# Weights laid out in order of use, another order of loads, the residual read straight from PSUM, and the queries of the expert stage spread over units 0 to 2

## What was changed

The weights are stored in the order in which the kernel loads them, so that a load reads one long run for each partition; the queries and keys of a head of attention come in one load instead of two or three. x is loaded before the modulation's weights, and ctx behind them; the first modulation product stands ahead of the transposes of x, and ctx is scaled and transposed later. After the output projection ScalarE squares each half-tile straight from PSUM, VectorE scales it by `row_ga` from PSUM, and the residual becomes one operation a tile, as does the last step of `f`. The matmuls of `mix`, the transposes of `f`, the queries, the scores and the parts of `topk` take other places in the lists of units 0 to 3. The semaphore increments with which ScalarE opens the retention stage stand ahead of its work on u.

```diff
+TOPKS = [(((), (), (), ())), (((), (), ((3, 0), (3, 1)), ((3, 2), (3, 3)))), (((), (), (), ((4, 0), (4, 1)))),
+         ((((4, 2), (4, 3)), ((5, 0), (5, 1)), ((5, 2),), ((5, 3),)))]
+TOPKS += [tuple(((n + 2, g),) for g in range(4)) for n in range(4, UNITS - 2)] + [((),) * 6] * 2
...
+def pieces(w, starts, width):
+    return np.stack([w[:, :, c:c + width].reshape(P, -1) for c in starts])
...
+    def packed(w, *index):
+        lead = w
+        for i in index[:-1]:
+            lead = lead[i]
+        last = index[-1]
+        if isinstance(last, int):
+            return lead[last].rearrange("p (k n) -> p k n", k=KT)
+        return lead[bass.ds(last, 1)].rearrange("o p (k n) -> p (o k) n", k=KT)
...
         load(small_t[:, :], small, "ld_small")
         load(rowsT[0:NROWS, :], rows, "ld_rows")
         load(x_in[:, 0:NT, :], x_v, "ld_x")
+        for n in range(4):
+            load(WC[n], packed(w_mod1, n), f"w_mod1_{n}")
+            if n == 1:
+                load(dec, decays.partition_broadcast(P), "ld_dec")
+                load(lamb, lam.partition_broadcast(P), "ld_lam")
         load(x_in[:, NT:NTA, :], ctx_v, "ld_ctx")
-        load(dec, decays.partition_broadcast(P), "ld_dec")
-        load(lamb, lam.partition_broadcast(P), "ld_lam")
-        for n in range(4):
-            load(WC[n], w_mod_v[:, :, n * C1:(n + 1) * C1], f"w_mod1_{n}")
...
         def ret_load(h, j):
-            for dst, base, width in (((0, RQ0, RDK), (RDK, RK0, RDK)), ((0, RV0, RDV),), ((0, RG0, RDV),))[j]:
-                load(slots[j][0][:, :, dst:dst + width], w_in_v[:, :, bass.ds(h * width + base, width)], f"ret_w_{j}")
+            load(slots[j][0], packed(w_ret, j, h), f"ret_w_{j}")
         def diff_load(h, b):
-            for j, base in enumerate((DQ0, DK0, DV0)):
-                load(d_raw[b][:, :, j * P:(j + 1) * P], w_in_v[:, :, bass.ds(h * P + base, P)], f"diff_w_{b}")
+            load(d_raw[b], packed(w_diff, h), f"diff_w_{b}")
         def mod_load(h, j):
-            load(mod_w, w_mod_v[:, :, bass.ds(h * C1 + 4 * C1 + j * G1, G1)], "mod_w")
+            load(mod_w, packed(w_mod2, j, h), "mod_w")
...
         load(x1, x_v, "ld_x2")
         for b in range(2):
             sp.wait_ge(s("br_proj"), 4 * (7 + b))
-            load(WC[b], br_v[2][:, :, b * C1:(b + 1) * C1], f"out_w_{b}")
-        load(wq_t, w_q_v[:, :, 0:PDK], "ld_wq")
-        load(keys_t, keys[0].rearrange("a k d -> k a d"), "ld_wq")
+            load(WC[b], packed(w_out, b), f"out_w_{b}")
+        load(wq_t, packed(w_q, 0), "ld_wq")
+        load(keys_t, keys[0].rearrange("k (a d) -> k a d", a=2), "ld_wq")
         with sp.Fori(0, PH - 1) as h:
             sp.wait_ge(s("q_proj"), 2 * h + 2 * NT)
-            load(wq_t, w_q_v[:, :, bass.ds(h * PDK + PDK, PDK)], "ld_wq")
-            load(keys_t, keys[bass.ds(h + 1, 1)].rearrange("o a k d -> k (o a) d"), "ld_wq")
+            load(wq_t, packed(w_q, h + 1), "ld_wq")
+            load(keys_t, keys[bass.ds(h + 1, 1)].rearrange("o k (a d) -> k (o a) d", a=2), "ld_wq")
...
-            vector_product(ps[:, 6 + n % 2, :], slice(0, C1), lambda k: WC[n][:, k, :]).then_inc(s("mod1_used"), 1)
-            if n >= 1:
-                turn_mod1(n - 1)
+        pe.wait_ge(s("ld_small"), 16)
+        pe.wait_ge(s("ld_rows"), 16)
+        pe.transpose(ps[:, 4, 0:NROWS], rowsT[0:NROWS, :], small_t[0:NROWS, 0:NROWS]).then_inc(s("rows_turned"), 1)
+        pe.wait_ge(s("csil_ready"), 1)
+        mod1(0)
+        for t in range(NT):
+            turn_x(t)
+        for n in range(1, 4):
+            if n >= 2:
+                pe.wait_ge(s("mod1_row"), n - 1)
+            mod1(n)
+            turn_mod1(n - 1)
         turn_mod1(3)
+        for t in range(NT, NTA):
+            turn_x(t)
         with pe.Fori(0, RH // 2) as i:
...
-        def mix(i):
+        def mix(i, first=0, end=KT):
             t, n = MIX[i]
-            if i >= 2:
-                pe.wait_ge(s("mix_out"), i - 1)
-            else:
+            if first == 0 and i >= 2:
+                pe.wait_ge(s("mix_scaled"), i - 1)
+            elif first == 0:
                 pe.wait_ge(s(f"out_w_{n}"), 16)
-            product(ps[:, 4 + i % 2, :], lambda k: mT[:, k, t * P:(t + 1) * P],
-                    lambda k: WC[n][:, k, :]).then_inc(s("mix"), 1)
+            for k in range(first, end):
+                last = pe.matmul(ps[:, 4 + i % 2, :], mT[:, k, t * P:(t + 1) * P], WC[n][:, k, :],
+                                 start=(k == 0), stop=(k == KT - 1))
+            if end == KT:
+                last.then_inc(s("mix"), 1)
         pe.wait_ge(s("m_copied"), NT)
-        for i in range(3):
-            mix(i)
+        mix(0)
+        mix(1)
         keys_of(0, 6)
-        queries_of_tile(0)
-        for i in range(3, 6):
-            mix(i)
-        queries_of_tile(1)
-        mix(6)
+        mix(2, 0, 6)
+        turn_f(0)
+        mix(2, 6)
+        tile_queries(0)
+        mix(3, 0, 1)
+        tile_scores(0)
+        mix(3, 1)
+        mix(4)
+        mix(5)
+        turn_f(1)
+        mix(6, 0, 2)
+        tile_queries(1)
+        mix(6, 2, 3)
+        tile_scores(1)
...
-                if n == 0:
-                    if e == 3:
-                        mix(7)
-                    elif e == 7:
-                        queries_of_tile(2)
-                    elif e == 11:
-                        queries_of_tile(3)
-                elif n == 1:
-                    if e in (5, 9):
-                        query_product(1, e // 9)
-                    elif e == 13:
+                if (n, e) == (0, 3):
+                    mix(6, 3)
+                elif (n, e) == (0, 15):
+                    mix(7)
+                elif (n, e) in ((0, 7), (1, 3)):
+                    turn_f(2 + n)
+                    tile_queries(2 + n)
+                    tile_scores(2 + n)
+                elif n == 2:
+                    if e in (3, 7):
+                        query_product(1, e // 7)
+                    elif e == 9:
                         key_scores(1)
                 elif 1 <= h < PH - 1:
...
-        def mix_copy(i):
+                do(pqT[:, a, t * P:(t + 1) * P], ps[:, (2 if t < 2 else 4) + a, 0:P]).then_inc(s("q_copied"), 1)
+        def mix_square(i):
             t, n = MIX[i]
+            second = MIX[i][0] in [m[0] for m in MIX[:i]]
+            total = half_ss[:, 4 * second + t:4 * second + t + 1]
             act.wait_ge(s("mix"), i + 1)
-            do(f_sb[:, t, n * 512:(n + 1) * 512], ps[:, 4 + i % 2, :]).then_inc(s("mix_out"), 1)
-        def mix_sum(t):
+            if i >= 2:
+                act.drain()
+            do(square_b[:, i % 2 * 512:(i % 2 + 1) * 512], ps[:, 4 + i % 2, :], ACT.Square, accum_out=total)\
+                .then_inc(s("mix_summed"), 1)
             act.drain()
-            do(square_b, f_sb[:, t, :], ACT.Square, accum_out=ss[:, t:t + 1])
-            act.drain()
-            do(rms[:, t:t + 1], ss[:, t:t + 1], ACT.Sqrt, scale=1.0 / D, bias=eps_t).then_inc(s("mix_rms"), 1)
+            if second:
+                do(rms[:, t:t + 1], total, ACT.Sqrt, scale=1.0 / D, bias=half_ms[:, t:t + 1]).then_inc(s("mix_rms"), 1)
+            else:
+                do(half_ms[:, t:t + 1], total, ACT.Identity, scale=1.0 / D, bias=eps_t)
...
+        do(csig[:, 0:1], eps_t, ACT.Sqrt)
+        mix_square(0)
+        mix_square(1)
         x1_sum(0)
-        mix_copy(2)
         act.wait_ge(s("keys_turned"), 1)
         do(keysT, ps[:, 6, 0:256].rearrange("p (a n) -> p a n", a=2)).then_inc(s("keys_copied"), 1)
         copy_f(0)
+        mix_square(2)
         copy_q(0)
-        mix_copy(3)
-        mix_sum(1)
+        mix_square(3)
         x1_sum(1)
-        mix_copy(4)
-        mix_copy(5)
+        mix_square(4)
+        mix_square(5)
+        soft_exp(0)
+        do(csig[:, 1:2], eps_t, ACT.Gelu)
...
-                if n == 0 and g == 0:
-                    mix_copy(6)
-                    mix_sum(2)
-                elif n == 0 and g == 1:
-                    mix_copy(7)
-                    mix_sum(3)
-                    x1_sum(2)
-                elif n == 0 and g == 2:
-                    x1_sum(3)
+                if (n, g) in ((0, 0), (0, 3)):
+                    mix_square(6 + n + g // 3)
+                if (n, g) in ((0, 1), (1, 0)):
+                    x1_sum(2 + n)
+                    copy_f(2 + n)
+                    copy_q(2 + n)
...
-        def residual_x1(t):
+        def mix_scale(i):
+            t, n = MIX[i]
+            dve.wait_ge(s("mix_summed"), i + 1)
+            half = slice(n * 512, (n + 1) * 512)
+            tt(f_sb[:, t, half], ps[:, 4 + i % 2, :], row_ga[:, half], ALU.mult).then_inc(s("mix_scaled"), 1)
+        def residual(t):
             dve.wait_ge(s("mix_rms"), t + 1)
             dve.reciprocal(rstd[:, t:t + 1], rms[:, t:t + 1])
             dve.drain()
-            stt(f_sb[:, t, :], f_sb[:, t, :], rstd[:, t:t + 1], row_ga, ALU.mult, ALU.mult)
-            dve.drain()
```

(191 more changed lines are left out.)

12 lines of the change are left out of this document (4 added, 8 removed).

## What the kernel has to compute

```python
        mix = (jax.nn.sigmoid(gr) * p_ret + jax.nn.sigmoid(gd) * p_diff) @ w_out[l]
        x = x + ga_a * rmsnorm(mix, post_mix_g[l])
        f = modulate(rmsnorm(x, pre_ffn_g[l]), sh_f, sc_f)
        x = x + ga_f * rmsnorm(peer_ffn(f, peer_w_q[l], peer_sub_keys[l], peer_u[l], peer_v[l]), post_ffn_g[l])
        # peer_ffn, of a block of 128 tokens xb:
        q = (xb @ w_q).reshape(PEER_TOK_BLOCK, PEER_HEADS, 2, PEER_HALF)
        sc = jnp.einsum('thad,hakd->thak', q, sub_keys).astype(jnp.float32)
        s_top, i_top = lax.top_k(sc, PEER_TOPK)
        # 16 x 16 sums of the two halves, the best 16 of them: s_fin, idx
        g = jax.nn.softmax(s_fin, axis=-1).reshape(PEER_TOK_BLOCK, E)
        act = jax.nn.gelu(jnp.einsum('td,ted->te', xb, u_tab[idx]).astype(jnp.float32), approximate=False)
        return jnp.einsum('te,ted->td', (g * act).astype(xb.dtype), v_tab[idx])
```

## Where the time went without the edit

| What | Value |
|---|---|
| median of 3 runs | 2336.01 us |
| the profiled execution, its own time | 2337.19 us |
| its span | 2335.4 us, 24154 instructions |
| mean granted TensorE clock | 0.946 |
| busy share: TensorE, weight load, VectorE, ScalarE, GpSimd | 86%, 53%, 58%, 26%, 35% |
| queue of the gathers (q0) | 73728 packets, 536.90 MB, 55.7% of 16 engines |
| shares of the chain that ended last | PE 52%, DMA 29%, DVE 12%, ACT 2% |
| DMA busy share, 0 to 20, 20 to 40, 40 to 60, 60 to 80 us | 0.75, 1.05, 0.66, 0.00 |
| DMA rate, 980 to 1000, 1000 to 1020, 1020 to 1040, 1040 to 1060 us | 322, 420, 259, 360 GB/s |
| DMA rate, 1060 to 1080, 1080 to 1100, 1100 to 1150 us | 422, 314, 421 GB/s |

### Its profile

One profiled execution on the slowest core, in us unless ns is written; L12 is line 12 of the kernel. 1 busy time (PEld: TensorE's weight loads), 2 busy tenths in 40 slices (PEclk: granted clock), 3 DMA queues, 4 the chain that ended last, 5 costly groups with the idle time before them and its releaser, 6 DMA issues.

```text
span 2335.4 us, 24154 instructions
## 1 busy us (share of the span) xinstructions
PE 2001.0 (86%) x8169; PEld 1240.9 (53%) x8169; DVE 1363.0 (58%) x3068; ACT 598.3 (26%) x1421; POOL 809.5 (35%) x586
## 2 busy tenths in 40 slices
PE   4999989999977999899888797797898887888876
PEld 2788878777867999454333343343343333333332
DVE  4322224444447353377776776767767767777766
ACT  5111123333333231242221221222222221221223
POOL 0222232211122333134444444444444444444442
PEclk8999999999989999999999899999898998998998
DMA  8111123222221133389999999999999999999997
GB/s 297 51 41 54 35 75 107 63 81 65 79 73 55 36 109 109 111 355 375 421 418 420 421 408 421 422 395 422 419 392 421 413 407 422 408 407 422 421 421 297
DMA packets 168701, 628.76 MB, mean 269 GB/s; under 512 B 10176, under 2 KB 95008, under 8 KB 102944
## 3 DMA queue, kind: packets, MB, share of 16 engines
q0 software_dynamic: 73728, 536.90, 55.7%
q1 hardware_dynamic: 94880, 90.71, 12.2%
HBM read 625.48 MB, written 2.10 MB: 269 GB/s over the span
## 4 chain that ended last, share of the span: by engine, by line
PE 52%; DMA 29%; DVE 12%; ACT 2%; issue 2%; DVEq 2%; POOL 0%; SPq 0%; ACTq 0%
PE ps L747 14%; DMA region_ab<-in_peer_uv,wring 11%; PE ps L404 10%; DMA work<-in_peer_uv,wring 10%; PE ps L411 7%; PE ps L413 7%; PE ps L412 7%; DMA wring<-in_peer_uv,wring 5%; PE ps L548 2%; DMA region_u<-in_peer_uv,wring 2%; DVE stat L1246 1%; PE ps L575 1%; DVE region_ab L1451 1%; DVE work L1451 1%; PE ps L496 1%
## 5 line engine op out<-in xcount | busy, mean ns | idle before, releaser
L1528 POOL DMA_INDIRECT work<-in_peer_uv,wring x188 | 219.3, 1166 | 339.0 <-PE ps L747 261.9
L1528 POOL DMA_INDIRECT region_ab<-in_peer_uv,wring x186 | 214.4, 1153 | 259.2 <-PE ps L747 243.7
L1451 DVE CUSTOM_DVE_ANT_0 work<-work,region_z 128x1024 f32<-128x1024 f32 x188 | 228.2, 1224 | 125.1 <-DMA work<-in_peer_uv,wring 118.3
L1451 DVE CUSTOM_DVE_ANT_0 region_ab<-region_ab,region_z 128x1024 f32<-128x1024 f32 x186 | 225.3, 1224 | 115.9 <-DMA region_ab<-in_peer_uv,wring 109.1
L747 PE MATMUL ps<-work,wring 128*128 128x512 f32 x380 | 188.7, 646 | 41.4 <-ACT wring L776 41.4
L747 PE MATMUL ps<-region_ab,wring 128*128 128x512 f32 x364 | 177.8, 637 | 40.1 <-ACT wring L776 40.1
L776 ACT ACTIVATE wring<-wring 128x4 f32<-128x4 f32 (+2 forms) x162 | 33.6, 207 | 696.2 <-DVE wring L1451 695.6
L747 PE MATMUL ps<-region_ab,tables 128*128 128x512 f32 x380 | 181.0, 622 | 35.4 <-ACT tables L776 35.3
L747 PE MATMUL ps<-work,tables 128*128 128x512 f32 x372 | 175.5, 617 | 33.3 <-ACT tables L776 33.2
L411 PE MATMUL ps<-w_slots,u_hi 128*128 128x256 f32 (+1 forms) x416 | 146.1, 351 | 25.4 <-ACTq L821 12.3
L747 PEld LDWEIGHTS ps<-work,wring 128*128 128x128 f32 x380 | 77.5, 208 | 148.9 <-issue 118.3
(11 more groups left out here) (252 smaller groups left out, 3965.8 us busy)
## 6 DMA issues: line engine op xcount, KB each, us to landing
region_z<-in_w_mod SPq DMA_DIRECT2D x16, 1024.0 KB, 5.6
wring<-in_w_in SPq DMA_DIRECT2D x20, 512.0 KB, 6.8
region_z<-in_w_in SPq DMA_DIRECT2D x8, 1024.0 KB, 5.4
wring<-in_w_q SPq DMA_DIRECT2D x8, 1024.0 KB, 6.7
tables<-in_w_in SPq DMA_DIRECT2D x12, 512.0 KB, 7.5
wring<-in_w_mod SPq DMA_DIRECT2D x2, 2048.0 KB, 20.9
wring<-in_w_in SPq DMA_DIRECT2D x4, 1024.0 KB, 8.5
region_o<-in_w_in SPq DMA_DIRECT2D x4, 1024.0 KB, 5.4
```

The source lines that it names most:

```text
L1451: dve.tensor_tensor_reduce(rows, rows, f_sb[:, t, :], 1.0, 0.0, ALU.mult, ALU.add, dots[:, b, e:e + 1]).then_inc(s("dots_done"), 1)
L1528: pool.indirect_dma_start(out=slot[i % NSLOTS], out_offset=None, in_=peer_uv[:, :], in_offset=bass.IndirectOffsetOnAxis(ap=idxs[:, n % NT, ...
```

## Expected

Loads and VectorE bound the start, TensorE the dense stages, and DMA of 537 MB of expert rows near 421 GB/s the end. Gains of 4 + 6 + 12 + 8 = 30 us gave 2306 us, range 2288 to 2324.

## Timing with the edit

New time over old: 1.0032, so close to no change.

The changed kernel takes 2346.28 us (median of 9 runs, the fastest 2340.72), against 2336.89 us for the kernel before on the same chip. One of the nine runs took 4953.40 us, a slow execution, and the ratio leaves it out. The ratio is 1.0032, with a 95% interval of 1.0023 to 1.0042: 0.32% slower, about 7.5 us. The profiled execution has a span of 2342.5 us, 7.1 us more than the one before.

What follows compares the result with a forecast made beforehand.

Steps and rivals of the forecast that it cites:

- four terms: Whole kernel: gains of 4 (start), 6 (before first gather), 12 (units 0 to 2) and 8 us (steady state), sum 30.
- the shortfall of the DMA rate in these units: Units 0 to 2, 980 to 1100 us: rate short of 421 GB/s by 20 us' worth; 12 us expected back.
- The strongest way to the other side: Units 0 to 2: VectorE, scaling half-tiles and running topk(2), delays dot products; lost 20 us double, 2346 us; slower 0.03.
- Before the first gather: Second half-tile's copy to transposes of f: PSUM squares and shorter residual save about 5 us, interleaved queries 1; 6 us.
- The start: Chain's start: x no longer waits for lam or first retention weights, which land some 5 us earlier; 4 us gained.
- Hidden loads in the dense stages: Dense stages: bound by TensorE, so faster weight loads there are hidden; no term in the sum.
- The steady stage: Later slices: dips to 392 to 413 GB/s lose about 15 us; long runs give back about 8 us.

## Looking back

### Why the prediction was wrong

The forecast was 2306 us, faster by 30 us from four terms; the kernel became 7.5 us slower.

**Main cause: the order of units 0 to 2.** The prediction took the shortfall of the DMA rate in these units as something that spreading the queries would mend, and counted 12 us back. Instead the changed kernel lost 20.1 us between its first and its 57th gather (175.5 against 155.4 us). With the order of these units alone put back it took 159.5 us there, and the whole kernel was level with the kernel before (ratio 1.0000 instead of 1.0032). What failed is that the prediction laid the shortfall to TensorE's work (the last half-tiles and the queries) and did not weigh the new places of that work against ScalarE's list. The square of the last half-tile stood on ScalarE ahead of the softmax of unit 1; ScalarE stood 16.54 us before it, then loaded three tables, and TensorE idled 6.32 us. With only that square moved behind the first weights of unit 1 the kernel took 2340.34 us and the ratio fell to 1.0008, so this one place is most of the loss in time; between the two gathers it is 9.4 of the 20.1 us (166.1 instead of 175.5). Putting back the rest of the order gave 6.6 us more there, and which of its moves gave them was not tested one by one. The other idle time, 4.70 us, lies behind topk(1), VectorE's search for the experts of unit 1, which stands ahead of the next dot products: only 4.46 us of the seventh half-tile now cover it, where a whole half-tile of 7.03 us stood before. After this idle time TensorE's granted clock was lower too: 0.50, its level of 1.2 GHz, from 1014.70 to 1019.00 us, where it was 1.00 (2.4 GHz) from 1005.70 to 1010.00 us, before TensorE fell idle. The 16 records of the sums took 9.79 us there and 7.13 us ahead of it.

**The strongest way to the other side** was named as VectorE holding back the dot products, at 2346 us. The time fits and the starved slots fit. The larger holder was ScalarE, through its order; and the dips of the steady stage did not stay. So it was not this sum that came true, and the match of 2346 is luck. VectorE's part shows too, in the 4.70 us behind topk(1); and with the last half-tile put back into unit 0, its square and scaling with it, both idle times were gone and a new one of 4.04 us stood behind topk(2).

**Before the first gather, 6 us from squares in PSUM and a shorter residual: right in size, but it did not carry to the end.** From the first matmul of the output projection (937.57 us before, 939.25 after) to the first gather it took 43.7 us before and 37.3 after, 6.4 us less. But behind the first eleven, a gather of units 0 and 1 needs a slot that TensorE has freed, and in the kernel before TensorE was busy 126.7 of the 135 us from 975 to 1110 us already. With the order of before put back, a lead of 6.4 us at gather 0 was 2.4 us at gather 56. The first gather came 4.7 us earlier (976.55 against 981.24), where this step and the start together were to make it 10, and the sum then carried a lead to the end of the kernel in full, which failed too.

**The start, 4 us because x and the first weights would come sooner: missed.** The first transpose of the retention stage came at 73.60 us instead of 74.37, 0.8 us earlier. x no longer waited, but ctx came last: ScalarE waited for it 6.6 us and took its sums before it split the first weights, which had landed. With the new layout alone, in the old order of loads, that transpose came at 72.30 us; so the new order at the start (of the loads and of ScalarE's work on ctx) cost 1.3 us of what the layout gave.

**Hidden loads in the dense stages, counted as nothing: not free in the traces.** The prediction said that faster weight loads there are hidden. They are, but they set GpSimd off earlier. In the kernel before, VectorE's sums of the rotation at 451.99 and 455.40 us took 0.43 us each; GpSimd's split of the next head's weights began between them, and the second came as its casts ended:

```profile
452.56 2.88 POOL L1536 CAST d_hi<-wring 128x1536 fp32r<-128x1536 f32 x2 [37.16 <-DMA wring<-in_w_in]
455.59 7.01 POOL L1539 TENSOR_TENSOR d_lo<-wring,d_hi 128x1536 fp32r<-128x1536 f32 x2
```

In the changed kernel the split begins at 448.75 us, and the rotation falls into it; GpSimd, then VectorE:

```profile
448.75 3.08 POOL L1614 CAST d_hi<-wring 128x1536 fp32r<-128x1536 f32 x2 [38.42 <-DMA wring<-in_w_diff]
451.97 7.01 POOL L1617 TENSOR_TENSOR d_lo<-wring,d_hi 128x1536 fp32r<-128x1536 f32 x2
```

```profile
449.58 0.91 DVE L1258 TENSOR_TENSOR work<-work 128x256 f32<-128x256 f32 x1
...
453.00 2.69 DVE L1258 TENSOR_TENSOR work<-work 128x256 f32<-128x256 f32 x1
```

One sum takes 2.69 us instead of 0.43. Over the attention stage its mean rises from 451 to 808 ns, and TensorE's waits ahead of its products with v from 9.8 to 16.6 us. Other waits of TensorE became shorter, so that all of them together rose less, from 28.8 to 31.9 us between 330 and 660 us. The Trainium skill, "SBUF — State Buffer", section "SBUF: two separate sides", states that a VectorE operation with two SBUF inputs and a GpSimd operation that reads SBUF lock a shared pair of ports for a whole instruction, and the later one waits; the trace agrees with its 2.69 us, as this sum ends at 455.69 us, when the first of GpSimd's two subtractions, half of the 7.01 us from 451.97, is over. With the packed load of attention alone the sum took 755 ns and these waits 15.4 us, and the ratio was 1.0010 (1.0000 to 1.0021). With only the expert stage's loads packed they stayed at 456 ns and 9.7 us.

**The steady stage, 8 us from long runs: right, within what one pair of traces can say.** Between gather 56 and the last the lag fell from 15.4 to 7.1 us, 8.3 us. A kernel with these loads as before, and only the load of attention packed, was 3.6 us faster there too, so the 8.3 are not exact. With the queries and keys of the expert stage packed and nothing else changed, the kernel took 2332.77 us, ratio 0.9977 (0.9966 to 0.9988): long runs beside the gathers are the part of the change whose gain is shown in the time.

In the two profiles the sum is: 0.8 us ahead at the start, 2.5 lost in the dense stages, 6.4 won before the first gather, 20.1 lost in units 0 to 2, 8.3 won in the steady stage: 7.1 us lost at the last gather. One thing stays open: kernels of the same code up to the first gather reached it between 974.8 and 980.7 us, so the 2.5 us of the dense stages are one draw of several. From the first transpose of the retention stage to the first matmul of the output projection it took 863.2 us in the kernel before and 863.7 with only the expert stage's loads packed, and 863.5 to 871.1 us in the changed kernel and the four variants of it or of the kernel before with all loads packed. That leans to a cost, but what the collision alone costs in time is known only to the interval of the attention load above.

### What to carry to other kernels

When work is spread over a loop's first rounds, write down for each engine what stands before and behind the moved step in its list: a step that waits for another engine holds everything behind it. Here a circle TensorE, ScalarE, TensorE cost TensorE 6.32 us. An earlier first transfer was worth only as much as the engine that frees the buffers could follow. Long runs were worth most for the loads that run beside the transfers of a transfer-bound stage; for hidden loads, look first at which engine their earlier landing sets off, and beside what it will run.

### What the runs showed of the hardware

A VectorE addition of two SBUF tiles of 128 x 256 took 0.43 us alone and up to 2.69 us while GpSimd converted or subtracted tiles of 128 x 1536 (1.47 to 3.59 us each in the kernel before). The plain queue moved the same 90.71 MB in 13,920 packets instead of 94,880, and its share of the DMA engines' time fell only from 12.2% to 10.2%.
